# Branch rows of a sample attention read out of PSUM by ScalarE instead of VectorE, and gathered-row products spread 6, 4, 6 over a batch

## The diff under test

The twelve reads of PSUM that make the branch rows of a batch go from VectorE to ScalarE, at the end of ScalarE's work on the batch. VectorE signals the reciprocals of the softmax sums by a second count of `v_pc` (so TensorE's wait on it counts two a batch). The 16 row products of a batch are spread 6, 4, 6 instead of 8, 2, 6: two of them go from before the masks and maxima of the compressed and window scores to after them, before the block selection.

```diff
--- before.py
+++ after.py
@@ -303,7 +303,7 @@
         v_qb, t_cmp, a_cmp, t_kt, a_kt = sem("qb_ready"), sem("cmp_kv_done"), sem("cmp_kv_stored"), sem("keys_transposed"), sem("keys_stored")
         t_wins, t_small, t_sel = sem("win_scores_done"), sem("cmp_new_scores_done"), sem("sel_scores_done")
         v_winm, v_cmpm, v_selm = sem("win_masked"), sem("cmp_max_ready"), sem("sel_masked")
-        a_p, v_pc, t_imp = sem("sample_exp_done"), sem("cmp_probs_ready"), sem("importance_done")
+        a_p, v_pc, t_imp = sem("sample_exp_done"), sem("cmp_probs_or_reciprocals_ready"), sem("importance_done")
         t_pt, a_pt, t_pv, v_or = sem("probs_transposed"), sem("probs_t_stored"), sem("values_done"), sem("branch_rows_ready")
         st_or, ld_os, a_gate = sem("branch_rows_stored"), sem("branch_rows_in"), sem("gate_exp_done")
         v_crep, t_pc, v_pck, t_pcs, v_pcm, a_pce = (sem("compress_repeated"), sem("pcmp_kv_done"), sem("pcmp_kv_stored"),
@@ -421,7 +421,7 @@
                         last = nc.tensor.matmul(ps[:, g, :], QB[:, hp], (PTB, KTG)[g % 2][:, hp], start=(hp == 0), stop=(hp == 1))
                     last.then_inc(t_sel, 1)
 
-                pe.wait_ge(v_pc, b + 1)
+                pe.wait_ge(v_pc, b * 2 + 1)
                 nc.tensor.matmul(ps[:, 7, 0:128], k_("groupsum"), PC, start=True, stop=True).then_inc(t_imp, 1)
 
                 def turn(n):
@@ -1187,6 +1187,16 @@
                             nc.scalar.activation(SS, SS, ACT.Exp, bias=smx[:, 1:2], scale=SCALE, accum_out=ssum[:, 1:2]).then_inc(a_p, 1)
                             for n in range(2, 7):
                                 probs(n)
+
+                            act.wait_ge(v_pc, at_batch(2, 2))
+                            act.wait_ge(st_or, at_batch(48, 48))
+                            act.wait_ge(t_pv, at_batch(7, 14))
+                            for kv in range(KVH):
+                                k = slice(32 * kv, 32 * kv + 32)
+                                nc.scalar.copy(OROW[k, 0], ps[k, 6, 64 * kv:64 * kv + 64])
+                                nc.scalar.activation(OROW[k, 2], ps[k, 6, 256 + 64 * kv:320 + 64 * kv], ACT.Copy, scale=srec[k, 2:3])
+                                last = nc.scalar.activation(OROW[k, 1], ps[k, 7, 256 + 64 * kv:320 + 64 * kv], ACT.Copy, scale=srec[k, 1:2])
+                            last.then_inc(v_or, 1)
                     gelu_exp(1)
                     mlstm_qk()
 
@@ -1588,7 +1598,7 @@
                                 o = (2 * hp + e) * 32
                                 nc.vector.tensor_copy(QB[64 * e:64 * e + 64, hp, o:o + 32].rearrange("p (g q) -> p g q", g=GRP),
                                                       QTS[64 * e:64 * e + 64, hp * 4:hp * 4 + 4, 8 * b:8 * b + 8]).then_inc(v_qb, 1)
-                        take(8)
+                        take(6)
 
                         dve.wait_ge(t_small, b + 1)
                         own(nc.vector.tensor_copy(PC[:, 0:127], ps[:, 7, 0:127]))
@@ -1606,7 +1616,7 @@
                         dve.wait_ge(a_p, 3 * b + 1)
                         own(nc.vector.reciprocal(srec[:, 0:1], ssum[:, 0:1]))
                         nc.vector.tensor_scalar(PC, PC, srec[:, 0:1], None, ALU.mult).then_inc(v_pc, 1)
-                        take(2)
+                        take(4)
 
                         dve.wait_ge(t_imp, b + 1)
                         own(nc.vector.reduce_sum(blk[:, 0:32], ps[:, 7, 0:128].rearrange("p (n c) -> p n c", c=4), AX))
@@ -1627,16 +1637,7 @@
                         nc.vector.tensor_scalar(smx[:, 1:2], smx[:, 1:2], -SCALE, None, ALU.mult).then_inc(v_selm, 1)
                         take(6)
                         dve.wait_ge(a_p, 3 * b + 3)
-                        own(nc.vector.reciprocal(srec[:, 1:3], ssum[:, 1:3]))
-
-                        dve.wait_ge(st_or, 48 * b + 48)
-                        dve.wait_ge(t_pv, 7 * b + 14)
-                        for kv in range(KVH):
-                            k = slice(32 * kv, 32 * kv + 32)
-                            own(nc.vector.tensor_copy(OROW[k, 0], ps[k, 6, 64 * kv:64 * kv + 64]))
-                            own(nc.vector.tensor_scalar(OROW[k, 2], ps[k, 6, 256 + 64 * kv:320 + 64 * kv], srec[k, 2:3], None, ALU.mult))
-                            ins = nc.vector.tensor_scalar(OROW[k, 1], ps[k, 7, 256 + 64 * kv:320 + 64 * kv], srec[k, 1:2], None, ALU.mult)
-                            own(ins) if kv < 3 else ins.then_inc(v_or, 1)
+                        nc.vector.reciprocal(srec[:, 1:3], ssum[:, 1:3]).then_inc(v_pc, 1)
 
                     gates(1)
```

## The computation

```python
def nsa_global_block(q, q_pos, kc, vc, kb, vb, n_sel):
    ...
    p = masked_softmax(jnp.einsum('bqkgd,bckd->bkgqc', q, kc) * scale, c_mask)
    o_cmp = jnp.einsum('bkgqc,bckd->bqkgd', p.astype(vc.dtype), vc)
    imp = jnp.sum(p, axis=2).reshape(B, NSA_KV_HEADS, Q, NB, SEL_BLOCK // CMP_STRIDE).sum(-1)
    ...
    top, idx = lax.top_k(score, n_sel)
    ...
    o_sel = jnp.einsum('bkqgm,bkqmd->bqkgd', p2.astype(vg.dtype), ...)
    return o_cmp, o_sel

def hybrid_layer(...):
    ...
    o_cmp, o_sel, o_win, nsa_rows, win_state = nsa_fn(q, kv)
    y_b = (g[..., 0:1] * o_cmp + g[..., 1:2] * o_sel + g[..., 2:3] * o_win).reshape(B, S, NSA_W)
    ...

def peer_block(x, wq, subkeys, u, v):
    ...
    act = jax.nn.gelu(jnp.einsum('td,thkd->thk', x, u[eidx]).astype(jnp.float32))
    return jnp.einsum('thk,thkd->td', (g * act).astype(x.dtype), v[eidx])
```

## Baseline

| | before |
|---|---|
| median of 3 runs | 2764.88 us (2759.26 to 2768.96) |
| profiled execution, its own time | 2762.86 us |
| its span in the trace | 2761.1 us |
| VectorE busy | 1946.3 us (70%) |
| ScalarE busy | 280.9 us (10%) |
| TensorE busy | 1527.8 us (55%) |
| mean DMA rate | 359 GB/s |

### Profiler output for the unedited kernel

One profiled execution on the slowest core, in us unless ns is written; L12 is line 12 of the kernel. 1 busy time (PEld: TensorE's weight loads), 2 busy tenths in 40 slices (PEclk: granted clock), 3 DMA queues, 4 the chain that ended last, 5 costly groups with the idle time before them and its releaser, 6 DMA issues.

```text
span 2761.1 us, 20920 instructions
## 1 busy us (share of the span) xinstructions
PE 1527.8 (55%) x6577; PEld 928.9 (34%) x6577; DVE 1946.3 (70%) x2696; ACT 280.9 (10%) x628; POOL 1085.8 (39%) x644
## 2 busy tenths in 40 slices
PE   7997887668995757967766766355375000000000
PEld 3453673224553426645555555111231000000000
DVE  0223187775887574677777778786585999999998
ACT  1021130000211001111111111000110000000000
POOL 0000003223444132134433334133215878888885
PEclk9998998778996778988888888567697555555555
DMA  8866779998999799999999998889989999999997
GB/s 280 263 213 213 264 274 378 414 414 342 369 412 354 281 380 384 324 359 400 404 388 386 407 393 339 274 301 368 397 345 390 422 405 416 422 422 422 423 421 296
DMA packets 264234, 991.01 MB, mean 359 GB/s; under 512 B 31425, under 2 KB 58246, under 8 KB 180312
## 3 DMA queue, kind: packets, MB, share of 16 engines
q0 software_dynamic: 92160, 671.13, 59.9%
q1 hardware_dynamic: 169912, 317.30, 32.8%
q10 hardware_dynamic: 2080, 1.59, 0.2%
HBM read 978.63 MB, written 19.77 MB: 362 GB/s over the span
## 4 chain that ended last, share of the span: by engine, by line
PE 30%; DMA 28%; POOL 17%; DVE 11%; issue 6%; SPq 5%; ACT 2%; DVEq 0%; POOLq 0%; ACTq 0%
POOL arena L1884 17%; DMA arena<-in_peer_v_dram,arena 9%; PE ps L785 8%; DMA arena<-in_w_in_dram 6%; DMA arena<-in_cache_nsa_kv_dram 5%; DMA arena<-in_peer_u_dram,arena 5%; PE ps L858 4%; DVE arena L1320 3%; PE ps L390 3%; PE ps L744 3%; PE ps L1019 3%; SPq L587 2%; PE ps L393 2%; SPq L588 2%; PE ps L421 1%
## 5 line engine op out<-in xcount | busy, mean ns | idle before, releaser
L1884 POOL DMA_INDIRECT arena<-in_peer_u_dram,arena x320 | 493.2, 1541 | 1080.8 <-DVE arena L1317 628.2
L1317 DVE CUSTOM_DVE_ANT_0 arena<-arena 128x2048 bf16<-128x2048 f32 x320 | 733.3, 2292 | 201.4 <-DMA arena<-in_peer_u_dram,arena 196.0
L1884 POOL DMA_INDIRECT arena<-in_peer_v_dram,arena x320 | 592.4, 1851 | 564.4 <-DVE arena L1320 194.6
L1320 DVE SCALAR_TENSOR_TENSOR arena<-arena 128x2048 f32<-128x2048 f32 x260 | 611.3, 2351 | 86.3 <-DMA arena<-in_peer_v_dram,arena 48.2
L785 PE MATMUL ps<-arena 128*128 128x512 f32 (+1 forms) x832 | 404.4, 642 | 89.2 <-DMA arena<-in_w_in_dram 81.3
L785 PEld LDWEIGHTS ps<-arena 128*128 128x128 f32 x832 | 169.9, 219 | 285.1 <-issue 273.6
L858 PE MATMUL ps<-arena 128*128 128x512 f32 (+1 forms) x384 | 198.2, 674 | 48.6 <-DMA arena<-in_w_out_dram 48.3
L744 PE MATMUL ps<-arena 128*128 128x512 f32 x288 | 143.0, 649 | 64.4 <-DMA arena<-in_peer_v_dram,arena 62.5
L858 PEld LDWEIGHTS ps<-arena 128*128 128x128 f32 (+1 forms) x384 | 74.0, 199 | 159.6 <-issue 158.1
L390 PE MATMUL ps<-arena 128*128 128x128 f32 x512 | 76.1, 323 | 93.2 <-DMA arena<-in_cache_nsa_kv_dram 93.2
L1019 PEld LDWEIGHTS ps<-arena 128*128 128x128 f32 x1024 | 118.4, 195 | 3.8 <-issue 3.8
(11 more groups left out here) (342 smaller groups left out, 1618.8 us busy)
## 6 DMA issues: line engine op xcount, KB each, us to landing
arena<-in_w_in_dram SPq DMA_DIRECT2D x96, 1024.0 KB, 5.7
arena<-in_w_out_dram SPq DMA_DIRECT2D x48, 1024.0 KB, 7.5
arena<-in_peer_wq_dram SPq DMA_DIRECT2D x48, 1024.0 KB, 9.5
arena<-in_cache_nsa_kv_dram SPq DMA_DIRECT2D x128, 384.0 KB, 8.4
arena<-in_cache_nsa_kv_dram SPq DMA_DIRECT2D x128, 128.0 KB
arena<-in_state_win_kv_dram SPq DMA_DIRECT2D x32, 256.0 KB, 21.6
out_s_win_dram<-in_state_win_kv_dram SPq DMA_DIRECT2D x1, 8064.0 KB
arena<-in_peer_u_dram,arena POOLq DMA_INDIRECT x320, 10.3
```

The costliest lines, as they stand in the source:

```text
L1317: nc.vector.tensor_tensor_reduce(out=PROD, in0=rows_in, in1=H[t], scale=1.0, scalar=0.0, op0=ALU.mult, op1=ALU.add, accum_out=DOTS[:, c:c ...
L1320: nc.vector.scalar_tensor_tensor(out=ACC[t], in0=rows_in, scalar=GG[:, t, c:c + 1], in1=ACC[t], op0=ALU.mult, op1=ALU.add).then_inc(g_used, 1)
L1884: nc.gpsimd.indirect_dma_start(BUF[SLOT[p]], None, tables[kind], bass.IndirectOffsetOnAxis(EIDX[:, t, c:c + 1].bitcast(U32), 0)).then_inc( ...
```

## On the chip

Slower: a run takes 3.2% more time than it did.

The change made the kernel slower: 2852.49 us (median of 4 runs, 2840.27 to 2866.45) against 2766.92 us for the kernel before in runs beside them, ratio 1.0315 (95% interval 1.0261 to 1.0369). The profiled execution has a span of 2838.4 us, 77.3 us more than the 2761.1 us of before; it was the fastest of the four.

The account below looks back on a forecast made before the run. The prediction took DMA to bound the sample attention loop: 0 to -4 us there and about -1 us at its end, together about -2 us. It forecast 2763 us, range 2749 to 2778.

Parts of the forecast that it names:

- DMA bounds the loop, and the change moves no byte.: Sample attention's batch loop: DMA share 0.98 to 1.03 and unchanged bytes leave the loop only 0 to -4 us.
- The way to the other side: Before page issues, full buffers leave DMA dry, then two gathers compete: 1.5 us a batch, 2777 us; chance of slower 0.28.
- Hidden behind the page load: Two products of 2.35 us behind the mask maximum delay selection about 3 us, costing only in the last batch.
- The reads moved to ScalarE: Twelve branch-row reads, 3.5 us a batch on VectorE, about 3 on ScalarE; almost none of 28 us on the path.

## Review

### Why the prediction was wrong

**The main cause, measured.** More gathered rows moved while the next pages were loading, and TensorE, which waits for the pages, began each batch later. From the last key transpose to TensorE's next start (the page load) the gathers moved 8.0 MB before and 12.5 MB after; this stretch grew from 38.9 to 49.6 us, and the batch from 66.6 to 77.2 us, TensorE's own 27 to 28 us being the same. Over all eight kernels that were run the page load rises by about 2.45 us per MB of gathered rows in it, from 37.5 to 50.5 us. The gathers that moved early are missing later, while TensorE works: there the DMA engines ran dry, 11.1 us a batch instead of 1.3 (one minus the DMA share, summed over windows of 2 us). The period less this dry time is 65.0 to 66.6 us in all eight. That is the same account in another form, since all eight move the same pages and the same number of gathers; it says where the time is, not why.

What brings it about is that two row products stand ahead of the block selection that stood behind it: with the branch reads on ScalarE, products spread 8, 2, 6 took 2767 and 8, 4, 4 took 2852 us, 6, 2, 8 took 2775 and 6, 4, 6 took 2852 us. It is not that they make the selection late: 8, 2, 6 with two products more in the middle that used no gathered rows had it as late and took 2754 us.

**How two products cost 10 us a batch.** Behind the scores they set two more gathers free just as SyncE begins to issue the next 16 pages. The pages and the window rows, 7 MB a batch, share about 410 GB/s with the gathers, so each gather of 1 MB in that stretch puts the pages off by some 2.5 us. Meanwhile VectorE goes on and takes its share of the next batch early: in the kernel after a gather started at 1564.2, 1567.5, 1571.1, 1574.6 and 1578.0 us, one in 3.5 us, until the pages landed at 1581.3. So a page load made longer draws in more gathers, which make it longer again. From 8, 2, 6 to 8, 4, 4, reads on ScalarE, the gathers started in the page load rose from 10.3 to 14.3 and the page load from 39.8 to 50.5 us. All this happens within one page load and does not build up over batches: the first was already 50.1 us long with 12.7 MB of gathers, where the kernel before had 38.0 us and 7.7 MB. When TensorE starts, VectorE has little left of the 16 products; it waits for the scores (17.8 us a batch in the kernel after, 2.5 before), the four buffers are full, SyncE may issue no page until the keys are transposed, and the DMA engines stand still. The order of these steps is pieced together from the traces; that the later selection does not start them is shown by the run with products that used no rows. That the lead of VectorE is part of it is shown by a wait: with its first share held until the pages had landed, the kernel with 6, 4, 6 took 2815 instead of 2852 us, and the gathers in the page load fell from 12.5 to 10.5 MB.

**"DMA bounds the loop, and the change moves no byte."** This is the step that failed: from it the prediction gave the loop 0 to -4 us, and seven batches of it cost 76 us. The bytes did stay the same, and the share of 0.98 to 1.03 was read rightly. But a share of 1 was a property of the order, not of the byte count: every stretch had some transfer allowed only because the products were spread 8, 2, 6. The prediction took the full DMA engines as a limit that holds under any order, and did not ask what keeps them full, nor which of the two streams goes first while TensorE waits for one of them.

**The way to the other side.** The prediction's rival had most of the mechanism: VectorE done with six products, buffers full, DMA dry, then more gathers against the pages. Its price, 1.5 us a batch and 2777 us in all, was seven times too small: the batch grew by 10.6 us. The 1.5 us is the middle of its 1 to 2 us dry; the two gathers that compete with the pages added nothing to it, though at 2.5 us each they come to 5 us. Measured were 11.1 us dry and five gathers more, since late pages let VectorE run further ahead. The size of the first share was also the wrong handle: with the reads on ScalarE, 6, 2, 8 took 2775 us and 8, 4, 4 took 2852 us.

**"Hidden behind the page load."** The prediction put the selection about 3 us later and called this hidden. The measured delay was 2.7 us, and it was indeed hidden: with the selection that late, but no gathers added, a kernel was 0.4% faster than before. Only the price was looked for in the delay, where it lay in what the products set free.

**The reads moved to ScalarE.** This part was right. The twelve reads, estimated at 3 us, took 2.8 us on ScalarE; the branch rows stayed off the path; with the reads moved and the products left at 8, 2, 6 the ratio was 1.0001 (0.9985 to 1.0016). The page "Perfetto Trace Analysis" of the Trainium skill, section "Optimizing Scalar/DVE Operations", says that moving work from VectorE to ScalarE may make sense if VectorE is saturated. It was not here, busy 48 to 54 us in windows of 66 to 68 us, and the run with the reads alone agrees: nothing gained. What was missed is that the two parts do not add: the split with the reads left on VectorE cost 47 us, and with them on ScalarE 85 us. The traces fit with the reads having been a pause of 3.5 us in which VectorE set no gather free (10.5 MB of gathers in the page load with it, 12.5 without); with 6, 4, 6 a pause of that length in that place was not tried.

**A slip of no weight.** From 1260 to 1725 us there are seven batches and not eight; the first begins at 1198 us.

### What to carry to other kernels

Where a slow consumer frees buffers for one stream and another stream waits for its own go-ahead, ask of every stretch which transfers are allowed in it and how many are left; a DMA share near 1 says that the order now fills every stretch, not that a new order will. Count what moves between the two sides of the critical load, and assume that late loads let the consumer run ahead and multiply the shift. Measure the bytes of each stream within the critical load, not the number of transfers started in it. Work that frees buffers is not neutral filler for another engine's wait: beside a load on the critical path, the same microseconds without new transfers were better here.

### What the runs showed of the hardware

- Gathers and page loads shared the DMA engines at a steady total: over eight kernels the page load rose by about 2.45 us per MB of gathered rows in it (7.4 MB with 37.5 us, 12.7 MB with 50.5 us), that is about 410 GB/s.
- With the reads on ScalarE, products spread 8, 2, 6 and two added products on VectorE that used no gathered rows, 4.7 us a batch, the kernel was faster than before (ratio 0.9957, 0.9937 to 0.9976), with an average of 403 GB/s over six batches against 395 in the kernel before.
- ScalarE read 32x64 out of PSUM in 0.20 us as a copy and 0.29 to 0.31 us with a scale per partition; VectorE had taken 0.22 and 0.28 us. Twelve of them ran in 2.8 us on ScalarE and 3.5 us on VectorE, where each waits for the one before.
